# Turning raw x behind the second expert stage, with the final norm folded into the first feed-forward's norm

### What does this kernel compute?

```python
def rms_norm(x, g):                       # EPS = 1e-6
    y = xf * lax.rsqrt(jnp.mean(xf * xf, axis=-1, keepdims=True) + EPS)
    return (y * g).astype(x.dtype)

# first_block, last layer and end
x = x + hierarchical_moe(rmsnorm(x, norm_ffn[l]), ...)
return rmsnorm(x, norm_final)             # stage "final"

# second_block, start
f = swiglu(rms_norm(x, g[0]), ffn_w_gate[0, 0], ffn_w_up[0, 0], ffn_w_down[0, 0])   # stage "ffn00"
x = x + 0.5 * rms_norm(f, g[1])

def swiglu(x, w_gate, w_up, w_down):      # 1024 x 2816, 1024 x 2816, 2816 x 1024
    return (silu(x @ w_gate) * (x @ w_up)) @ w_down
```

### Which lines change?

The stage "final" no longer scales x before TensorE turns it. TensorE waits for the x of the expert stage and turns that. The final norm's weights are loaded as an eighth set of rows at the start of the kernel, turned with the others, and multiplied once into the weights of the first feed-forward's norm by GpSimd. ScalarE takes the squares of raw x, then its quarters of `hT_high`, then the squares of the scaled x, and only then splits the up block. VectorE adds the experts' sums first, then subtracts the gate block, takes its quarters of `hT_high`, scales x for the residual, makes `hT_low`, forms the product of both norms' factors and the diagonals, and then subtracts the up block. ScalarE's table load for the root comes ahead of the gate block's split.

```diff
@@ gpsimd
             pool.wait_ge(S.rows_taken, 2)
+            pool.tensor_tensor(gT[:, 2, :], gT[:, 2, :], final_gT, ALU.mult).then_inc(S.wr_scaled, 1)
@@ tensor, transpose_x
-                        pe.wait_ge(S.x_ready, TT * (stages.index(name) - 1) + t + 1)
+                        made = stages.index(name) - (2 if name == "ffn00" else 1)
+                        pe.wait_ge(S.x_ready, TT * made + t + 1)
@@ tensor, mixer
-                    pe.transpose(PS[:, 3, 88:136], param_rows[0:48, 2, :], ident[0:48, 0:48]).then_inc(S.rows_turned, 1)
+                    pe.transpose(PS[:, 3, 88:144], param_rows[0:56, 2, :], ident[0:56, 0:56]).then_inc(S.rows_turned, 1)
@@ scalar
+            def take_ffn_hT(gain):
                 for b in (0, 2):
                     act.wait_ge(S.hT_psum, w.to(S.hT_psum))
...
+            def final():
+                table_for_roots()
+                act.wait_ge(S.wr_scaled, 3)
+                count_loads("ffn00")
+                high("ffn00", 0, "gate")
+                for t in range(TT):
+                    x_now()
+                    act.activation(hp[:, t, :], x[:, t, :], ACT.Square, accum_out=ss[:, t:t + 1]).then_inc(S.act_step, 1)
+                    act.wait_ge(S.act_step, w.to(S.act_step))
+                roots(root, ss, D, S.root_ready)
+                take_ffn_hT(FFN_GAIN["ffn00"])
+                for t in range(TT):
+                    x_now()
+                    act.activation(hp[:, t, :], x[:, t, :], ACT.Square, accum_out=ssc[:, t:t + 1]).then_inc(S.act_step, 1)
+                    act.wait_ge(S.act_step, w.to(S.act_step))
+                roots(rootc, ssc, D, S.root_ready)
+                high("ffn00", 0, "up")
...
                 elif name == "final":
-                    first_high("ffn00")
-                    table_for_roots()
-                    norm()
+                    final()
@@ scalar, loads of the rows
+                             (param_rows[48:56, 2, :], a["norm_final"].rearrange("(k p) -> k p", p=P))):
@@ vector, end of moe
-                if l == 1:
-                    low("ffn00", 0, "gate")
                 for t in range(TT):
                     v.wait_ge(M.combined, w.to(M.combined))
                     add_experts(t).then_inc(S.x_ready, 1)
@@ vector, ffn
                 w.past(S.hT_odd, 2)
+                if name == "ffn00":
+                    final_gain = gain_rows()
+                    v.wait_ge(S.root_ready, w.to(S.root_ready))
+                    reciprocal(rstdc, root)
+                    for t in range(TT):
+                        v.scalar_tensor_tensor(x[:, t, :], x[:, t, :], rstdc[:, t:t + 1], final_gain,
+                                               ALU.mult, ALU.mult).then_inc(S.x_ready, 1)
+                    w.past(S.x_ready, TT)
...
                 v.wait_ge(S.root_ready, w.to(S.root_ready))
-                reciprocal(rstd, root)
+                if name == "ffn00":
+                    reciprocal(rstd, rootc)
+                    v.tensor_tensor(rstd, rstd, rstdc, ALU.mult).then_inc(S.dve_step, 1)
+                    v.wait_ge(S.dve_step, w.to(S.dve_step))
+                else:
+                    reciprocal(rstd, root)
                 for t in range(TT):
                     last = v.tensor_scalar(FB.sF[:, t, 0:P], ident, rstd[:, t:t + 1], None, ALU.mult)
                 last.then_inc(S.diag_made, 1)
+                if name == "ffn00":
+                    low(name, 0, "up")
@@ vector, stages
                 elif name == "final":
-                    gain = gain_rows()
-                    for t in range(TT):
-                        v.wait_ge(S.root_ready, w.to(S.root_ready))
-                        reciprocal(rstd[:, t:t + 1], root[:, t:t + 1])
-                        v.scalar_tensor_tensor(x[:, t, :], x[:, t, :], rstd[:, t:t + 1], gain,
-                                               ALU.mult, ALU.mult).then_inc(S.x_ready, 1)
-                        v.wait_ge(S.x_ready, w.to(S.x_ready))
-                    low("ffn00", 0, "up")
+                    v.wait_ge(S.wr_scaled, 3)
+                    low("ffn00", 0, "gate")
```

More of the change, by code:

```diff
@@ L169, in build @@
         ident_r, causal_r = sb("ident_r", [P, P], F32R), sb("causal_r", [P, P], F32R)
-        params = sb("params", [P, 152])
+        params = sb("params", [P, 160])
+        final_gT = params[:, 152:160]
         gT = params[:, 0:80].rearrange("p (n k) -> p n k", k=KT)
@@ L489, in first_slot @@
             return sum(LOADS[name[:3]] for name in stages[:stages.index(stage)])
-        ROWS, PARAMS = 16 * 7, 16 * 12
+        ROWS, PARAMS = 16 * 8, 16 * 12
         block = ctx.enter_context(nc.Block())
@@ L1058, in moe @@
                 keep_clock(3, 6)
-                pe.wait_ge(S.wr_scaled, 2)
+                pe.wait_ge(S.wr_scaled, 3)
                 for k in range(KT):
@@ L1647, in ffn @@
                     w.past(S.hT_psum)
-                x_now()
-                act.activation(FB.junk, x[:, 1, :], ACT.Square, accum_out=ss[:, 1:2]).then_inc(S.act_step, 1)
-                act.wait_ge(S.act_step, w.to(S.act_step))
-                roots(root, ss, D, S.root_ready)
+            def final():
[7 more added lines that the diff above has]
+                    act.wait_ge(S.act_step, w.to(S.act_step))
+                roots(root, ss, D, S.root_ready)
+                take_ffn_hT(FFN_GAIN["ffn00"])
[5 more added lines that the diff above has]
+                high("ffn00", 0, "up")
+            def ffn(name, following):
+                if name != "ffn00":
+                    x_now()
+                    act.activation(FB.junk, x[:, 0, :], ACT.Square, accum_out=ss[:, 0:1]).then_inc(S.act_step, 1)
+                    act.wait_ge(S.act_step, w.to(S.act_step))
+                    take_ffn_hT(FFN_GAIN[name])
+                    x_now()
+                    act.activation(FB.junk, x[:, 1, :], ACT.Square, accum_out=ss[:, 1:2]).then_inc(S.act_step, 1)
+                    act.wait_ge(S.act_step, w.to(S.act_step))
+                    roots(root, ss, D, S.root_ready)
                 def silu(b):
@@ L1815, in _ @@
                              (param_rows[16:32, 2, :], a["nsa_cmp_pos_k_2"][0].rearrange("(j r) d -> j (r d)", r=2)),
-                             (param_rows[32:48, 2, :], a["nsa_cmp_pos_v_2"][0].rearrange("(j r) d -> j (r d)", r=2))):
+                             (param_rows[32:48, 2, :], a["nsa_cmp_pos_v_2"][0].rearrange("(j r) d -> j (r d)", r=2)),
+                             (param_rows[48:56, 2, :], a["norm_final"].rearrange("(k p) -> k p", p=P))):
                 act.dma_start(dst, src).then_inc(S.rows_loaded, 16)
@@ L1979, in mixer @@
                     v.wait_ge(S.rows_turned, w.to(S.rows_turned))
-                    v.tensor_copy(params[:, 16:152], PS[:, 3, 0:136]).then_inc(S.rows_taken, 1)
+                    v.tensor_copy(params[:, 16:160], PS[:, 3, 0:144]).then_inc(S.rows_taken, 1)
                     v.wait_ge(S.rows_taken, w.to(S.rows_taken))
```

### What does the profiler show before the change?

How to read it: one execution, slowest core, us unless ns; L and a number is a source line. 1 busy time by engine, 2 the same in 40 slices (tenths; PEclk the granted TensorE clock), 3 DMA queues, 4 the chain that set the end, 5 groups by cost and what they waited for, 6 DMA issues and landing times.

```text
span 2144.1 us, 29006 instructions
## 1 busy us (share of the span) xinstructions
PE 2062.1 (96%) x12249; PEld 1429.7 (67%) x12249; DVE 848.9 (40%) x1225; ACT 677.4 (32%) x956; POOL 16.2 (1%) x29
## 2 busy tenths in 40 slices
PE   8999999999999999999998999899999999999998
PEld 7854444444497444444447998799989974657997
DVE  6831111111475111111116555555475541465554
ACT  5421111111352111111115333433353331463333
POOL 2000000000000000000000000000000000000000
PEclk9999999999999999999999999899999999899999
DMA  8589999999748999999998625444555344404620
GB/s 272 237 377 428 429 428 428 429 427 429 298 158 357 425 428 428 427 430 428 428 424 318 233 100 202 181 161 154 187 195 198 138 169 155 159 1 158 236 98 20
DMA packets 117391, 599.08 MB, mean 279 GB/s; under 512 B 6259, under 2 KB 21835, under 8 KB 92732
## 3 DMA queue, kind: packets, MB, share of 16 engines
q1 hardware_dynamic: 115170, 592.01, 68.7%
q0 software_dynamic: 1888, 5.78, 1.0%
q10 hardware_dynamic: 250, 0.08, 0.0%
HBM read 596.80 MB, written 1.05 MB: 279 GB/s over the span
## 4 chain that ended last, share of the span: by engine, by line
PE 82%; DMA 12%; DVE 4%; ACT 1%; issue 1%; SPq 0%; DVEq 0%; ACTq 0%
PE PS L1124 21%; PE PS L971 16%; PE PS L1138 11%; PE PS L984 8%; DMA ring<-in_w_expert_up 6%; DMA work<-in_w_expert_up 4%; PE PS L958 4%; PE PS L1212 3%; PE PS L817 3%; PE PS L1111 2%; PE PS L994 2%; PE PS L869 2%; PE PS L1365 1%; DMA ring<-in_ffn_w_up 1%; DVE x L1887 1%; PE PS L1011 1%
## 5 line engine op out<-in xcount | busy, mean ns | idle before, releaser
L1397 ACT ACTIVATE split<-ring 128x2048 fp32r<-128x2048 f32 x132 | 253.3, 1921 | 424.9 <-PE PS L1124 268.5
L1911 DVE TENSOR_TENSOR split<-ring,split 128x2048 fp32r<-128x2048 f32 x132 | 302.4, 2293 | 178.6 <-ACT split L1397 173.3
L1124 PE MATMUL PS<-hT_high,split 128*128 128x256 f32 x2560 | 329.1, 281 | 0.0
L1124 PEld LDWEIGHTS PS<-hT_high,split 128*128 128x128 f32 x2560 | 316.5, 189 | 2.8
L971 PE MATMUL PS<-ring,xs 128*64 128x512 f32 x1344 | 301.8, 604 | 16.4 <-DMA ring<-in_w_expert_up 16.4
L1138 PE MATMUL PS<-split,ffn_hid 128*128 128x512 f32 x1056 | 246.9, 390 | 0.0
L971 PEld LDWEIGHTS PS<-ring,xs 128*64 128x64 f32 x1344 | 99.3, 139 | 213.0 <-issue 201.5
L984 PE MATMUL PS<-ring,work 128*64 128x512 f32 x672 | 226.6, 595 | 0.0
L1138 PEld LDWEIGHTS PS<-split,ffn_hid 128*128 128x128 f32 x1056 | 195.5, 188 | 39.0
L2175 DVE TENSOR_TENSOR work<-PS,work 128x512 f32<-128x512 f32 x32 | 22.1, 692 | 396.3 <-PE PS L971 396.3
L1124 PE MATMUL PS<-hT_low,split 128*128 128x256 f32 x1280 | 178.3, 282 | 0.0
(11 more groups left out here) (309 smaller groups left out, 2002.6 us busy)
## 6 DMA issues: line engine op xcount, KB each, us to landing
ring<-in_w_expert_gate SPq DMA_DIRECT2D x44, 2048.0 KB, 26.0
ring<-in_w_expert_down SPq DMA_DIRECT2D x42, 2048.0 KB, 29.2
ring<-in_w_expert_up SPq DMA_DIRECT2D x40, 2048.0 KB, 25.8
work<-in_w_expert_up SPq DMA_DIRECT2D x24, 2048.0 KB, 25.8
work<-in_w_expert_down SPq DMA_DIRECT2D x22, 2048.0 KB, 26.9
work<-in_w_expert_gate SPq DMA_DIRECT2D x20, 2048.0 KB, 26.4
ring<-in_ffn_w_gate SPq DMA_DIRECT2D x20, 2048.0 KB, 8.3
ring<-in_ffn_w_up SPq DMA_DIRECT2D x20, 2048.0 KB, 8.7
```

The source lines that it names most:

```text
L1124: last = pe.matmul(PS[:, bank, ft * SEQ:(ft + 1) * SEQ], split_cols(b, kind, part)[:, k, ft * P:(ft + 1) * P], hx[:, k, :], start=(n_ == 0 ...
L1397: return act.activation(o, i, ACT.Copy)
L1911: v.tensor_tensor(at[:, 1], src, at[:, 0], ALU.subtract).then_inc(S.w_low, 1)
```

### How long did it take before?

| | us |
|---|---|
| median of 3 runs | 2147.93 |
| lowest and highest run | 2145.64, 2148.13 |
| the profiled execution | 2145.97 |
| its span | 2144.1 |
| PE (TensorE) busy | 2062.1 (96%) |
| DVE (VectorE) busy | 848.9 (40%) |
| ACT (ScalarE) busy | 677.4 (32%) |

### Did it help?

Run time stayed within half a per cent, down by 0.25%.

Ten runs of each kernel gave a median of 2140.19 us (2139.35 to 2148.6) after the change and 2146.81 us (2143.29 to 2148.88) before it. The ratio is 0.9975, with a 95% interval of 0.9964 to 0.9987: 0.25% faster, 2.8 to 7.7 us by the interval, while the medians are 6.6 us apart.

What follows compares the result with a forecast made beforehand. TensorE was held to lack inputs, with VectorE's 14.5 us plus 1.1 us setting the up products: 3.1 us saved, less 0.5 us for the clock, gives 2.6 us less. Forecast 2145.3 us, 0.12% less, within 2143.0 to 2148.0.

Steps and rivals of the forecast that it cites:

- VectorE's chain sets the up products: End of experts' sums to up products: 14.5 us of VectorE work lets 3.1 of some 6 us arrive.
- The path before the change: Before TensorE turns x: gate subtraction (2.29 us) and two scalings (1.28 us each) leave VectorE's path, some 6 us earlier.
- a mean clock of 0.82: TensorE's gap from 1136.0 until the normed x is there: granted clock averages 0.82.
- The size of the sum: At the up products: 3.1 us saved less 0.5 us for the clock, 2.6 us less in all.
- the allowance of 1.1 us for small steps: On VectorE before the up products: 1.1 us for reciprocals, diagonals and handovers, on top of 14.5 us.
- the forecast's reading of the up products' start at 1154.31 us: First feed-forward before the change: up products start at 1154.31 us; after it, near 1151.2.
- The term of 0.5 us for the clock: TensorE's wait for the low part of x, near 1148: a partial fall priced 1.5 us may touch up products; 0.5 taken.
- The clock's danger: Gate and up products both at TensorE's lower clock: 11.4 us more, 1.5 already paid, giving 2154.7 us; slower: chance 0.04.
- The range: Whole kernel: 2143.0 to 2148.0 us around 2145.3 us; within 0.2% chance 0.83.
- a gain over 4.3 us: Whole kernel faster by over 0.2%: would take 4.3 us, more than VectorE's chain lets through; chance 0.13.

Runs made afterwards that it cites:

- the one with the gain handed back: Changed kernel plus 15 dense, unused matmuls of 512 columns behind its first up products; 2147.29 us, ratio 0.9995 to the kernel before.

### Why was the prediction right in its mechanism and wrong in its range?

The main cause of the measured gain: TensorE no longer waits through VectorE's gate subtraction, ScalarE's split of the up block and table load, and the first scaling before it turns x, nor does it pay the lower clock for the turning and the gate products on the path. From the last of the experts' sums to the up products of the first feed-forward it took 18.5 us before (two traces, 18.49 and 18.56 us) and 15.11 us after (four traces, 15.11 to 15.12 us). That is 3.4 us of 2147, 0.16%. Kernels compared run for run agree: ratios of 0.9975 (0.9964 to 0.9987) and 0.9983 (0.9971 to 0.9996) in two sets of runs. Over both sets and the runs beside the other experiments, the mean of 58 runs before is 2147.2 us and that of 22 runs after is 2143.3 us, 3.9 us apart.

**VectorE's chain sets the up products (right).** The prediction held that TensorE would turn x some 6 us earlier, but that only about 3 us would arrive, since adds, both subtractions, the odd quarters, the scalings and the low part all stay on VectorE. TensorE did begin 6.2 us earlier after the last of the experts' sums, and the chain of waits then ran 15.1 us on VectorE without a break; TensorE stood only 0.37 us idle for it at the end. With the two scalings done twice, the products on the low part came 2.65 us later for 2.56 us of work. With the order of the work changed alone and the scaled x turned as before, the interval was 17.28 us: 1.2 us come from the order, the other 2.2 us with turning raw x.

**The path before the change (in part left out).** The forecast named as work taken from ahead of the turning only VectorE's gate subtraction and scalings. The chain of waits before the change ran instead over ScalarE: the up block landed at 1136.54, and its split (1.91 us) and the table load (1.28 us) stood ahead of the squares. The forecast also gave TensorE's gap a mean clock of 0.82; that holds from 1136 to 1140 alone, and from 1140 to 1143 it was 0.50. Neither enters its sum, which starts from what VectorE has to do after the change.

**The size of the sum (a term off).** The forecast was 15.6 us on VectorE from the first half combined, 3.1 us saved, less 0.5 us for the clock: 2.6 us. The chain took less and 3.4 us were saved: the allowance of 1.1 us for small steps was too large by 0.45 us (from 1136.11, where VectorE starts on the first half, to the up products at 1151.26 it was 15.15 us). The rest of the difference is the forecast's reading of the up products' start at 1154.31 us, where TensorE's own timeline has 1154.07. The term of 0.5 us for the clock was wrong: the clock cost nothing here. The clock did fall under the 32 products on the high part (5.55 us, against 4.02 us when the fall came later), but these products end 1.11 us before the low part is there, and the fall costs nothing.

**The clock's danger (a real mechanism, but not reached).** The forecast's way to a slower kernel was that TensorE's waits would carry the lower clock into the products on the path. At the changed kernel's waits of 1.86 and 1.11 us this did not happen. With 2.6 us more on VectorE the last wait grew to 5.28 us and it did: the products on the low part took 3.78 us instead of 2.18, and the up products came 3.95 us late rather than 2.6. The forecast's price for it, 11.4 us over gate and up products alike, no run showed.

**The range (the step that failed).** It started from the median of three runs, 2147.93 us, as though it were exact (ten runs gave 2146.81 us), and put the range's lower end at 2143.0 us and a chance of 0.13 on a gain over 4.3 us, because VectorE's chain lets no more through. The measured median, 2140.19 us, lay below that end. The chain argument bounds what the change gives; it doesn't bound a median of ten runs. The kernel before alone ranged from 2143.15 to 2154.59 us over 58 runs, and the changed one had a median of 2140.19 us in one set and 2144.74 us in the other, unaltered. So of the first median, 6.6 us lower, the change's own part is the joint's 3.4 us as far as the runs show, and the 4.3 us that the forecast called out of reach were passed by a median while the joint gave 3.4.

Where the excess came from is shown in part. In the two profiles it was the attention stage: 64 products in 8.81 or 7.12 us by whether the clock fell at the wait ahead of them, and 32 in 5.92 or 4.25 us by how early it fell. The first of these falls came in the traces of the kernel before, of the changed kernel profiled once more, of the one with the gain handed back and of the one with the scalings twice; it was missing in the changed kernel's first trace and in the one with the order alone changed. The wait ahead of it was 1.5 us whether it came or not. With the falls taken from both kernels by matmuls in those waits, the medians were 2144.08 and 2141.8 us, 2.3 us apart (4.5 us by their ratios to the kernel before). With 3.3 us of dense matmuls behind the changed kernel's up products, the difference to the kernel before was gone (0.9995, 0.9984 to 1.0007), though 2 to 3 us would still fit into that interval. The Trainium skill, in TensorE: Matmul & The Clock Gate, section What's actually happening, says that the window by which the clock is set runs free and isn't reset at a kernel's start, so that the point of transition depends on where in it the kernel's first matmul lands. That the same kernel had the fall in one trace and not in another, behind waits of 1.50 and 1.51 us, agrees; the window itself no run here shows.

**Arrival at the joint.** Kernels also reach the joint at different times: the last of the experts' sums began between 1135.6 and 1136.5 us in three traces of kernels that turn the scaled x, and between 1136.2 and 1140.6 us in five traces of kernels that turn raw x. Near 110 us all eight still lay within 1.2 us of each other, so the eighth row load isn't the cause. The changed kernel, unaltered, has both an early and a late arrival, 1136.15 and 1140.30 us, and 3.4 of these 4.15 us are two falls of the clock at the head of the expert stages: 18 matmuls in 7.10 us instead of 4.43, and 32 in 5.29 us instead of 3.81. So a large part of the scatter is there without any change of code.

**What stays open.** Whether kernels that turn raw x arrive late more often was not tried. If they did, the whole kernel would gain less than the joint's 3.4 us, and the medians differ by 3.2 and 6.6 us. Nor did any run separate a gain of 3.4 us from one of 5 us in the kernel's whole time: that the joint is all of it rests on the intervals in the traces.

### What carries over to other kernels?

When work is taken off one engine's path, ask which engine still has to do it ahead of the next product: here transposes that came 6.2 us earlier were worth 3.4 us, because VectorE still had 15.15 us of work ahead of the up products, and that could be added up from rows before the change. Ask too whether the products under a fall of the clock set the end: here 1.5 us of it were hidden where they ended 1.11 us before the next input was there, and 1.6 us were paid where a longer wait stood ahead of products on the path. For gains of a few tenths of a per cent, measure the interval at the place of the change in several traces, as it repeated to 0.01 us in four traces of the changed kernel and to 0.07 us in two of the kernel before, and give the median of a whole kernel a range no narrower than its own runs show.

### What did the runs show of the hardware?

At one wait of 1.5 us in the sparse attention stage, behind 32 narrow products and 8 transposes, the clock fell to its lower level in four of six traces without fed matmuls. The fall cost 1.7 us on the 64 products behind it (8.81 against 7.12). With six matmuls of 512 columns in that wait the granted clock stayed at 1.00 in both traces that had them. The expert stages scatter too: the last of their sums began up to 5.0 us apart in traces of kernels with the same code up to there but for the new norm's row load, its turning and its product (1135.58 and 1140.62), and 4.15 us apart in two traces of one kernel (1136.15 and 1140.30).
